# Two hid sets of three down projections as 2 by 2 blocks with seven block products in place of eight

**Profiler page.** One profiled execution on the slowest core, in us unless ns is written; L12 is line 12 of the kernel. 1 busy time (PEld: TensorE's weight loads), 2 busy tenths in 40 slices (PEclk: granted clock), 3 DMA queues, 4 the chain that ended last, 5 costly groups with the idle time before them and its releaser, 6 DMA issues.

```text
span 1066.9 us, 15528 instructions
## 1 busy us (share of the span) xinstructions
PE 1059.6 (99%) x5008; PEld 887.2 (83%) x5008; DVE 697.6 (65%) x893; ACT 585.5 (55%) x861; POOL 231.0 (22%) x423
## 2 busy tenths in 40 slices
PE   9999999999999999999999999999999999999997
PEld 7888888888889888888888888888888988888886
DVE  5666656667697666665566666556776975666654
ACT  6555544565775654554455544445657756445453
POOL 0444321004450022230102222010134300222200
PEclk9999999999999999999999999999999999999999
DMA  7988788658797688776668887676688966888862
GB/s 248 276 245 238 240 277 261 190 171 251 243 316 223 179 246 245 235 242 219 214 202 253 242 244 240 206 229 186 187 252 254 325 213 184 252 242 241 243 197 79
DMA packets 181030, 246.23 MB, mean 231 GB/s; under 512 B 18964, under 2 KB 126272, under 8 KB 180976
## 3 DMA queue, kind: packets, MB, share of 16 engines
q1 hardware_dynamic: 162640, 198.82, 59.6%
q0 software_dynamic: 17936, 46.21, 14.9%
q10 hardware_dynamic: 400, 0.51, 0.1%
HBM read 222.13 MB, written 23.34 MB: 230 GB/s over the span
## 4 chain that ended last, share of the span: by engine, by line
PE 99%; DMA 0%; DVE 0%; ACT 0%; issue 0%; DVEq 0%
PE acc L1615 21%; PE acc L1617 21%; PE acc L1616 21%; PE acc L1704 7%; PE acc L1706 7%; PE acc L1707 7%; PE acc L1634 3%; PE acc L1643 2%; PE acc L1638 1%; PE acc L1591 1%; PE mixed L1638 1%; PE score L1638 1%; PE score L1615 1%; PE score L1616 1%; PE score L1617 1%; PE mixed L1666 1%
## 5 line engine op out<-in xcount | busy, mean ns | idle before, releaser
L1074 DVE TENSOR_TENSOR w_lo<-raw,w_hi 128x1024 fp32r<-128x1024 f32 x376 | 458.5, 1224 | 294.8 <-ACT w_hi L662 292.8
L662 ACT CAST w_hi<-raw 128x1024 fp32r<-128x1024 f32 x375 | 392.0, 1049 | 402.6 <-PE acc L1617 256.0
L1615 PE MATMUL acc<-w_hi,xm 128*128 128x512 f32 x912 | 356.4, 391 | 0.0
L1617 PE MATMUL acc<-w_lo,xm 128*128 128x512 f32 x912 | 354.9, 389 | 0.0
L1616 PE MATMUL acc<-w_hi,xm 128*128 128x512 f32 x912 | 354.9, 389 | 0.0
L1617 PEld LDWEIGHTS acc<-w_lo,xm 128*128 128x128 f32 x912 | 171.2, 188 | 35.8
L1615 PEld LDWEIGHTS acc<-w_hi,xm 128*128 128x128 f32 x912 | 171.2, 188 | 35.7
L1616 PEld LDWEIGHTS acc<-w_hi,xm 128*128 128x128 f32 x912 | 171.2, 188 | 35.2
L512 POOL DMA_DIRECT2D hid_scratch<-by_token_at x176 | 96.3, 554 | 314.1 <-DVE by_token_at L1191 312.1
L1704 PE MATMUL acc<-w_hi,hm 128*128 128x512 f32 x354 | 137.4, 388 | 0.0
L1706 PE MATMUL acc<-w_hi,hm 128*128 128x512 f32 x354 | 137.3, 388 | 0.0
(11 more groups left out here) (183 smaller groups left out, 876.5 us busy)
## 6 DMA issues: line engine op xcount, KB each, us to landing
raw<-in_ffn_w_gate_dram SPq DMA_DIRECT2D x176, 256.0 KB, 3.1
raw<-in_ffn_w_up_dram SPq DMA_DIRECT2D x176, 256.0 KB, 3.6
raw<-in_ffn_w_down_dram SPq DMA_DIRECT2D x176, 256.0 KB, 3.6
raw<-in_w_in_dram SPq DMA_DIRECT2D x160, 256.0 KB, 3.4
hid_scratch<-by_token_at POOLq DMA_DIRECT2D x176, 64.0 KB, 3.1
part<-hid_scratch POOLq DMA_DIRECT2D x44, 256.0 KB, 3.5
raw<-in_w_out_dram SPq DMA_DIRECT2D x32, 256.0 KB, 3.7
gate_scratch<-acc_lo POOLq DMA_DIRECT2D x64, 64.0 KB, 3.2
```

The source lines that it names most:

```text
L662: nc.scalar.copy(w_hi[:, s, 0:tiles, :], raw[:, s, 0:tiles, :]).then_inc(hi_split, 1)
L1074: nc.vector.tensor_tensor(w_lo[:, s, 0:tiles, :], raw[:, s, 0:tiles, :], w_hi[:, s, 0:tiles, :], ALU.subtract).then_inc(lo_split, 1)
L1615: nc.tensor.matmul(s[:, t, :], xh, wh[:, k], start=not u and not k, stop=False, skip_group_check=True)
L1617: mm = nc.tensor.matmul(s[:, t, :], xh, wl[:, k], start=False, stop=(u, k) == (GU_UNITS - 1, GK - 1), skip_group_check=True)
```

**Old kernel.**

- time, median of 3 (range): 1067.97 us (1067.63 to 1068.64)
- the profiled execution: 1068.8 us, span 1066.9 us
- TensorE (PE) busy: 1059.6 us, 99% of the span, 5008 matmuls
- VectorE (DVE) busy: 697.6 us, 65%
- ScalarE (ACT) busy: 585.5 us, 55%
- `w_lo`, line 1074, 128x1024 on DVE: 376 times, mean 1224 ns
- `w_hi`, line 662, 128x1024 on ACT: 375 times, mean 1049 ns
- granted TensorE clock: 0.998 of full speed

**Reference program.**

```
D_MODEL, SEQ, DEPTH, D_FF = 1024, 256, 2, 2816

def swiglu(h, w_gate, w_up, w_down):
    return (jax.nn.silu(h @ w_gate) * (h @ w_up)) @ w_down

for l in range(DEPTH):
    x = x + 0.5 * swiglu(rmsnorm(x, norm_ffn1_g[l]), ffn1_w_gate[l], ffn1_w_up[l], ffn1_w_down[l])
    h = rmsnorm(x, norm_mix_g[l])
    ... # two token mixers on columns of h @ w_in[l], their gated merge
    x = x + merged @ w_out[l]
    x = x + 0.5 * swiglu(rmsnorm(x, norm_ffn2_g[l]), ffn2_w_gate[l], ffn2_w_up[l], ffn2_w_down[l])
return rmsnorm(x, final_g)
```

**Patch.** In three of the four feed-forward blocks (all but the last), hid sets 0 and 1 of the down projection are multiplied differently. The two hid tiles (even, odd), the two token blocks and the two column halves of a set form 2 by 2 blocks on either side. Before, they are eight block products of three matmuls. After, they are seven: sums of hid blocks (`four_blocks`, `four_rounded`, `four_remainders`, made while gate and up are multiplied) and sums of weight blocks (`weight_sums`, on VectorE, in two ring slots that are not loaded) take part. A set now takes four ring slots in the first half in place of one in each half: the first slot holds one block that is multiplied, with three matmuls, and the other three hold two each, with six. The four extra accumulators lie in PSUM banks of `score` and `mixed`; `sevens_taken` and `sevens_late` bring them to `x_tok`. The order of the sets in the first half is 2, 3, 4, 0, 5, 6, 1, 7 and on; the second half takes sets 2 to 10. VectorE's and ScalarE's loops over the gate and up sets have two sets more written out ahead of them, and `lam_rows` and `lam_prod` now lie in `attn`.

```diff
 HID_LAST_BUT_ONE, HID_LAST = 3, 6
-X_ADDED, X_SQUARED, X_BLOCKS, X_ROUNDED = LAST_UNITS, LAST_UNITS + 1, LAST_UNITS + 1, LAST_UNITS + 6
+SEVENS = (0, 1)
+FIRST_HALF = (2, 3, 4, 0, 5, 6, 1, 7, 8, 9, 10)
+SECOND_HALF = tuple(range(len(SEVENS), LAST_UNITS))
+SEVEN_SLOTS = (UK // 2, UK, UK, UK)
+DOWN_TILES = tuple(n for u in FIRST_HALF for n in (SEVEN_SLOTS if u in SEVENS else (UK,)))
+FIRST_SLOTS, LAST_SEVEN = len(DOWN_TILES), 12
+DOWN_TILES += (UK,) * len(SECOND_HALF)
+DOWN_SLOTS = len(DOWN_TILES)
+X_ADDED, X_SQUARED, X_BLOCKS, X_ROUNDED = FIRST_SLOTS, FIRST_SLOTS + 1, FIRST_SLOTS + 1, FIRST_SLOTS + 6
+SEVENS_TAKEN, SEVENS_LATE = LAST_SEVEN + 1, FIRST_SLOTS + 3
+BY_S1, BY_S2, BY_S3, BY_S4 = range(4)
...
         square = sb("square", [2 * QT, HALF])
+        four_sums = sb("four_sums", [2 * CONV_T, SEQ], F32R)
+        four_raw = square[:, 0, :].rearrange("p (s a n) -> p s a n", s=4, a=QUARTERS)
+        product_1, partial_2, partial_3 = (square[:, n, :] for n in (1, 2, 3))
...
         side = [score[:, 0, :], score[:, 1, :], ps_c, ps_d]
+        bank_1, bank_5, bank_6, bank_7 = side
...
-            def down(w, l):
+            def seven_products(w, l, u):
+                for k, cols in ((LAST_K * u, (cols_of(0), cols_of(1))), (LAST_K * u + 1, (cols_of(1), cols_of(0)))):
+                    s = slot[0] % RING
+                    wait(sp, (lo_split, split.now))
+                    for n in range(2):
+                        sp.dma_start(by_rows(raw[:, s, :, :], 2)[:, n:n + 1, :],
+                                     rows(w, l)[:, k:k + 1, cols[n]]).then_inc(loaded[s], 16)
+                    split.add()
+                    slot[0] += 1
+                split.add(2)
+                slot[0] += 2
...
+            def four_rounded(u):
+                fours.add()
+                wait(act, (four_made, fours.now))
+                nc.scalar.copy(four_sums[:, 4 * u:4 * u + 4, 0:P],
+                               square[:, 0, :].rearrange("p (s n) -> p s n", s=4)).then_inc(four_hi, 1)
...
+                if not last:
+                    four_rounded(0)
+                gate_up(PAIR, 1, False)
+                if not last:
+                    four_rounded(1)
+                gate_up(2 * PAIR, 0, False)
...
-                for n in range(2 * LAST_UNITS):
-                    hi()
+                units_done.add(DOWN_SLOTS)
+                before = split.now - LEAD + RING
+                for n in range(DOWN_SLOTS):
+                    hi((DOWN_TILES + LEAD * (UK,))[n + LEAD])
                     if n == HID_LAST_BUT_ONE:
                         rounded((GU_ITERS - 2) * PAIR, 1)
                     if n == HID_LAST:
                         rounded((GU_ITERS - 1) * PAIR, 0)
+                    if n == SEVENS_TAKEN:
+                        wait(act, (used, before + LAST_SEVEN + 1))
+                        nc.scalar.copy(product_1, bank_1).then_inc(product_copied, 1)
...
+            def four_blocks(b):
+                backs[b].add(16)
+                hid_at = tokens_last(back[b])
+                (even_0, even_1), (odd_0, odd_1) = ([hid_at[:, k, t] for t in range(QT)] for k in range(PAIR))
+                s1, s2, s3, s4 = (four_raw[:, n] for n in (BY_S1, BY_S2, BY_S3, BY_S4))
+                wait(dve, (hid_back[b], backs[b].now))
+                own(nc.vector.tensor_tensor(s1, even_1, odd_1, ALU.subtract))
+                nc.vector.tensor_tensor(s3, even_0, even_1, ALU.subtract)
+                own(nc.vector.tensor_tensor(s2, s1, even_0, ALU.subtract))
+                nc.vector.tensor_tensor(s4, odd_0, s2, ALU.add).then_inc(four_made, 1)
...
+            def four_remainders(u):
+                fours.add()
+                wait(dve, (four_hi, fours.now))
+                nc.vector.tensor_tensor(four_sums[:, 4 * u:4 * u + 4, P:2 * P],
+                                        square[:, 0, :].rearrange("p (s n) -> p s n", s=4),
+                                        four_sums[:, 4 * u:4 * u + 4, 0:P], ALU.subtract).then_inc(four_lo, 1)
+            def weight_sums():
+                a, b, c, d = (by_rows(raw[:, (slot[0] + n) % RING, :, :], 2) for n in range(4))
+                a_loaded, b_loaded, made_1, made_2 = (loaded[(slot[0] + n) % RING] for n in range(4))
+                w_11, w_12, w_22, w_21 = a[:, 0], a[:, 1], b[:, 0], b[:, 1]
+                b_laps = 2 if slot[0] % RING == RING - 1 else 1
+                wait(dve, (a_loaded, loads.now + 32), (b_loaded, loads.now + 32 * b_laps), (lo_split, split.now + RING))
+                own(nc.vector.tensor_tensor(c[:, 0], w_11, w_12, ALU.add))
+                nc.vector.tensor_tensor(c[:, 1], w_22, w_12, ALU.add).then_inc(made_1, 32)
+                own(nc.vector.tensor_tensor(d[:, 0], c[:, 0], w_22, ALU.add))
+                nc.vector.tensor_tensor(d[:, 1], d[:, 0], w_21, ALU.add).then_inc(made_2, 32)
+            def x_of_sevens(t, c, added):
+                x_at = x_tok[:, t, cols_of(c)]
+                return nc.vector.scalar_tensor_tensor(out=x_at, in0=added, scalar=0.5, in1=x_at, op0=ALU.mult, op1=ALU.add)
+            def sevens_taken(done):
+                sevens.add()
+                wait(dve, (used, done), (product_copied, sevens.now))
+                own(nc.vector.tensor_tensor(partial_2, bank_6, product_1, ALU.add))
+                x_of_sevens(0, 0, bank_1)
+                own(nc.vector.tensor_tensor(partial_3, bank_7, partial_2, ALU.add))
+                own(x_of_sevens(1, 0, partial_3))
+            def sevens_late():
+                nc.vector.tensor_tensor(partial_2, bank_5, partial_2, ALU.subtract)
+                own(nc.vector.tensor_tensor(partial_3, bank_5, partial_3, ALU.subtract))
+                x_of_sevens(0, 1, partial_2)
+                own(x_of_sevens(1, 1, partial_3))
...
                     lo()
+                    if four is not None and four < len(SEVENS):
+                        four_blocks(b)
+                    else:
+                        backs[b].add(16)
                     remainder(kt, b, moving)
 
-                gate_up(0, 0, False)
...
                 before = split.now - LEAD + RING
-                for n in range(2 * LAST_UNITS):
+                for v in backs:
+                    v.add(16)
+                for n in range(DOWN_SLOTS):
+                    tiles = (DOWN_TILES + LEAD * (UK,))[n + LEAD]
                     if n == X_ADDED:
-                        new_x(0, 0.5, before + LAST_UNITS)
-                    lo()
+                        new_x(0, 0.5, before + FIRST_SLOTS)
+                    if tiles < UK:
+                        weight_sums()
+                    lo(tiles)
                     if n == HID_LAST_BUT_ONE:
                         remainder((GU_ITERS - 2) * PAIR, 1)
                     if n == HID_LAST:
                         remainder((GU_ITERS - 1) * PAIR, 0)
+                    if n == SEVENS_TAKEN:
+                        sevens_taken(before + LAST_SEVEN + 1)
+                    if n == SEVENS_LATE:
+                        sevens_late()
...
+                def product(bank, x_at, row, first=False):
+                    r = slot[0] % RING
+                    wh, wl = (by_rows(v[:, r, :, :], 2)[:, row] for v in (w_hi, w_lo))
+                    xh, xl = x_at
+                    nc.tensor.matmul(bank, xh, wh, start=first, stop=False, skip_group_check=True)
+                    nc.tensor.matmul(bank, xl, wh, start=False, stop=False, skip_group_check=True)
+                    return nc.tensor.matmul(bank, xh, wl, start=False, stop=False, skip_group_check=True)
...
                 s = None
                 for c in range(2):
-                    first, s = s, new_set()
+                    if last or not c:
+                        first, s = s, new_set()
+                    else:
+                        s = second
...
+                    for u in range(LAST_UNITS) if last else (FIRST_HALF, SECOND_HALF)[c]:
                         r = slot[0] % RING
+                        if not last and not c and u in SEVENS:
+                            new = u == SEVENS[0]
+                            even, odd = LAST_K * u, LAST_K * u + 1
+                            s1, s2, s3, s4 = ((four_sums[:, 4 * u + n, 0:P], four_sums[:, 4 * u + n, P:2 * P])
+                                              for n in (BY_S1, BY_S2, BY_S3, BY_S4))
+                            fours.add()
+                            wait(pe, (hid_lo, hidden.now - FT // PAIR + u + 1), (four_lo, fours.now),
+                                 (hi_split, unit.now + 1), (lo_split, unit.now + 1 + RING))
+                            if new and first_ffn:
+                                pe.wait_ge(bias_copied, 1)
+                            product(bank_1, x_of(even, 0, hm), 0, new).then_inc(used, 1)
+                            next_slot()
+                            product(s[:, 0, :], x_of(odd, 0, hm), 1)
+                            if new:
+                                second = new_set()
```

(92 more changed lines are left out.)

**Outcome.** The kernel now needs 0.61% more time.

The changed kernel took 1074.33 us, median of 7 runs (1070.95 to 1077.48), against 1068.05 us before (1067.63 to 1068.64): a ratio of 1.0061, 95% interval 1.0050 to 1.0073. It is 6.3 us slower, with 18 matmuls fewer. The profiled execution took 1075.99 us, with a span of 1074.2 us.

What follows compares the result with a forecast made beforehand. The prediction took TensorE to bound the kernel: 18 matmuls fewer save 4.1 us (best case 1063.9 us), less about 2 us given back by late slots, so 1065.7 us, with a range of 1063.7 to 1067.6.

Steps and rivals of the forecast that it cites:

- the saving: First down projection, three blocks: 18 matmuls fewer at 0.227 us each, 4.1 us, all on the path that sets the end.
- the time to land: Second set's weights: loadable only once the first set's last slots are split, then 4.1 us to land.
- the lateness of the second set: Second slot of the second set 0.4 to 1 us late, giving back 1.2 to 3 us over three blocks.
- room for the additions: End of the half: the eight additions fall where VectorE has room.
- Slower by over 0.2%: Whole kernel: chance 0.08, against 0.54 for faster by over 0.2% and 0.38 for within 0.2%.

**Why the prediction was wrong.**

**The main cause.** The change made weights come late to the second of the two sets. Of the four ring slots of a seven (a set multiplied with seven block products) two hold sums and take no load, and the loads for the slots behind wait until the seven's slots are split, which comes after its four sums. So in the first block no load was issued for 10.9 us, and then six were issued in 3.2 us. The second set's four loads were the last two of these and two more, issued when the first set's last slot had been split; they took 3.7 to 5.9 us to land, and only then could VectorE make the second set's sums (2.8 us). TensorE was left idle at the first two slots of the second set in every block (5.3 us in six waits), ran at half clock behind them in the first, and waited another 2.1 us at the next stages. With each load of these down projections cut from 256 to 64 KB, and every instruction of the compute engines kept, the pause in issuing was as long, but the kernel took 0.9988 of the time before (0.9979 to 0.9998) in place of 1.0061, and the profile, which is of its fastest run, shows none of these waits. By the ratios that gives back 7.8 of the 10.4 us between forecast and result (6.3 lost, 4.1 not gained).

**The loads and VectorE's sums are links of one chain.** With the sums alone cut to an eighth, the ratio was 0.9994 (0.9984 to 1.0004): about 2 us less of VectorE's work per set takes the loss from the second and third blocks (58.48 us both, against 60.86 and 62.12), but not from all of the first (61.14 us). In the first block the attention bias makes its round trip through DRAM beside the loads; that this is the reason is not shown. With both cut it was 0.9969 (0.9957 to 0.9982). So neither alone is the whole cause. With only one of the two sets changed, the same pause in issuing cost TensorE no wait at a ring slot: it hurts where a second set needs sums of what is loaded next. That only room ahead of the second set was lacking is refuted: with it moved two slots later the kernel got slower (1082.29 us, ratio 1.0144), and in the fastest of its runs VectorE stood idle 4.12 us for weights that had not landed. Whether a load lands late because many are issued at once or because other transfers run beside it, no run separates.

**Right: the saving.** Eighteen matmuls at 0.227 us were to give 4.1 us. With the loads and the sums both cut, the profiled blocks were 1.35, 1.36 and 1.35 us shorter than before, six matmuls each. (The forecast's 1065.7 us is 0.2 us under its own sum, 1067.97 less 4.1 plus 2, which changes nothing here.)

**The step that failed: the time to land, and with it the lateness of the second set.** The forecast had the first slot of the second set on time and the second 0.4 to 1 us late, 1.2 to 3 us over three blocks. It reckoned with a load of 4.1 us from the split of the first set's last slot, the median of a stage in which the longest pause between issues was 3.8 us. From the end of that split to the start of the sums 5.4, 5.0 and 5.0 us passed in the three blocks. In the first block TensorE was done with the slots before the second set 7.6 us after that split: 4.1 us for the load, 2.8 for the sums and 0.6 for the first split would have just fitted, and with 5.4 the first slot is 1.2 us late, an estimate from the timeline. Measured were idle times of 1.26 us at the first and 0.81 us at the second slot in the first block, and near 0.8 us at each in the others. The ordinary slot before the set was late as well (ScalarE waited 1.86 us for it). And each wait cost more than its idle time: the second block, with 1.6 us idle, lost 2.4 us.

**Missed: what an idle TensorE costs after it starts again.** The forecast put this at nothing. In the first block the granted clock fell to 0.51 after the two waits, which is the 1.2 GHz level. Seven starts in a row from 150.43 us took 3.11 us where 1.59 would do. In the second and third blocks, after 1.6 us of idleness in two pieces, the clock stayed at 1.00. The Trainium skill (TensorE: Matmul & The Clock Gate, What's actually happening) says that a gate on the clock goes by how busy TensorE has been. The first block agrees with it: the clock fell behind 2.1 us of idleness in two pieces.

**Missed: the next stage.** The second half of the down projection has two slots less, so the new x, on its trip through DRAM, has 5.4 us less to arrive. The forecast spoke of room for the additions only. TensorE waited 1.34 and 0.77 us at the two mixer stages. With the transposes one slot earlier these waits went, but the time hardly changed (1074.62 us, ratio 1.0052, 1.0035 to 1.0069). And with the small loads they went by themselves: in the first block the trip from the first transpose to the use of x took 14.2 us instead of 16.4 (before the change also 14.2). So most of this, too, goes with crowded transfers.

**The sum of it.** In the profiled run of the changed kernel the three blocks lost some 12 us: 5.3 idle at the second set, 2.1 at the next stages, 0.4 at one slot behind the second set, 1.5 at half clock, and some 2.9 in slower starts after the waits, which were not taken apart.

**The chance.** Slower by over 0.2% had 8 in 100. The margin was reckoned slot by slot from the medians of one trace, and the result hung on about a microsecond in a transfer; the changed kernel's times spread over 6.5 us, those before over 1 us.

**What to carry to other kernels.**

A ring that holds computed data in slots meant for loads loses prefetch depth just where the consumer goes faster through it. The pause in loading need not cost anything by itself: one such set did no harm here, and a second one close behind it did. Count for such a stretch when each load can be issued and how long a load takes when the queue has run empty and then refills, beside every other transfer that may run there, and add what must be computed on the loaded data before it can be used. Where TensorE is 99% busy, removing matmuls pays only as far as the supply has slack: with one of the two sets per block the kernel took 0.9993 of the time before (0.9983 to 1.0002), and the second cost more than both could save.

**What the runs showed of the hardware.**

- A load of 64 KB landed in 2.0 us and one of 256 KB in 4.8 us, medians of the first down projection in the kernel with small loads and in the changed one. The Trainium skill (DMA: Bandwidth & Descriptors, Anatomy of one DMA — SWDGE (gpsimd) path) gives a fixed cost of about 2.0 us and the bytes at 436 GB/s on top, for transfers issued by GpSimd; an estimate from that page is 2.2 us for 64 KB and 2.6 us for 256 KB. These loads are issued by SyncE. The small load is near it; the large one took nearly twice as much, in a queue with other loads and the bias transfers.
- The clock fell to half after 1.26 and 0.81 us of idleness with one product of three matmuls between, and not after 0.79 and 0.80 us with the same between. It fell in the kernel with the later second set, after 2.11 and 0.21 us.
- The kernel with the later second set varied from 1074.43 to 1088.42 us in four runs. The profile shows one of them, the fastest; what the slower ones waited for stays open.
